# Activation halves side by side: one 512-column matmul for each high weight tile in a decoder trunk

## The diff under test

The high and low halves of each activation tile are laid side by side, `[P, chunks, 2, SEQ]`. A `w_hi` tile is then multiplied once with 512 columns, to 512 columns of the bank, and a `w_lo` tile once with the 256 high columns, to the second 256 columns of the bank. Where a block is scaled by `rstd`, ScalarE first copies the second half of the bank to SBUF (`correction`), and VectorE adds it to the first half and then multiplies. Where a block goes to the residual, VectorE adds the first half and then the second. `unit_tokens` is left as it was.

```diff
-    in_hi = sb("in_hi", [P, DC, SEQ], F32R)
-    in_lo = sb("in_lo", [P, DC, SEQ], F32R)
+    inputs = sb("inputs", [P, DC, 2, SEQ], F32R)
+    in_hi, in_lo = inputs[:, :, 0, :], inputs[:, :, 1, :]
...
-                    o = acc[bank][:, m, 0:SEQ]
-                    pe.matmul(o, w_hi[:, s, kk, c], x_hi[:, k, :], start=(k == 0), stop=False)
-                    pe.matmul(o, w_hi[:, s, kk, c], x_lo[:, k, :], start=False, stop=False)
-                    mm = pe.matmul(o, w_lo[:, s, kk, c], x_hi[:, k, :], start=False, stop=(k == last_k))
+                    pe.matmul(acc[bank][:, m, :], w_hi[:, s, kk, c], x[:, k, :, :], start=(k == 0), stop=False)
+                    mm = pe.matmul(acc[bank][:, m, SEQ:2 * SEQ], w_lo[:, s, kk, c], x[:, k, 0, :],
+                                   start=False, stop=(k == last_k))
...
+        def take_correction(bank, const, i, stride, joined, first):
+
+            act.wait_ge(multiplied, RING + const + i * stride)
+            if not first:
+                act.wait_ge(halves_joined, joined - 1)
+            act.activation(correction[:, :, :], acc[bank][:, :, SEQ:2 * SEQ], ACT.Copy).then_inc(correction_ready, 1)
...
-            update(b).then_inc(x_updated, 1)
+            pair = residual[:, bass.ds(2 * b, 2), :]
+            dve.tensor_tensor(pair, pair, acc[bank][:, :, 0:SEQ], ALU.add).then_inc(x_main, 1)
+            dve.wait_ge(x_main, PAIRS * (stage - 1) + 1 + b)
+            dve.tensor_tensor(pair, pair, acc[bank][:, :, SEQ:2 * SEQ], ALU.add).then_inc(x_updated, 1)
             finish_pair(stage, b, g_column)
...
-        def scale_block(dst, bank):
-
-            return dve.tensor_tensor(dst, acc[bank][:, :, 0:SEQ], two_wide(rstd), ALU.mult)
+        def scale_block(dst, bank, joined):
+
+            dve.wait_ge(correction_ready, joined)
+            dve.tensor_tensor(dst, acc[bank][:, :, 0:SEQ], correction[:, :, :], ALU.add).then_inc(halves_joined, 1)
+            dve.wait_ge(halves_joined, joined)
+            return dve.tensor_tensor(dst, dst, two_wide(rstd), ALU.mult)
```

More of the change, by code:

```diff
@@ L66 @@
 UNITS = U_DOWN[1] + PAIRS * OUT_UNITS
+J_FOX = 0
+J_GU = [J_FOX + 3 * PAIRS]
+J_DIFF = J_GU[0] + 2 * FFN_BLOCKS
+J_GU.append(J_DIFF + 2 * PAIRS)
 B_FOX = 0
@@ L129, in trunk @@
     rstd = sb("rstd", [P, SEQ])
-    rstd_col = sb("rstd_col", [P, TT])
     square_sum = sb("square_sum", [P, 2, SEQ])
@@ L135, in trunk @@
     mean_sq = sb("mean_sq", [P, 2, SEQ])
-    small = sb("small", [P, 32])
-    scaled = sb("scaled", [P, 4])
+    small = sb("small", [P, 16])
+    rstd_col, scaled = small[:, 6:8], small[:, 9:13]
     bias_tile = sb("bias_tile", [P, 2, SEQ])
+    correction = sb("correction", [P, 2, SEQ])
     region = top[0]
-    heads_hi = sb("heads_hi", [P, DC, SEQ], F32R)
-    heads_lo = sb("heads_lo", [P, DC, SEQ], F32R)
+    heads = sb("heads", [P, DC, 2, SEQ], F32R)
+    heads_hi, heads_lo = heads[:, :, 0, :], heads[:, :, 1, :]
     rows16_at = top[0]
@@ L176, in trunk @@
     top[0] = region
-    hidden_hi = sb("hidden_hi", [P, FC, SEQ], F32R)
-    hidden_lo = sb("hidden_lo", [P, FC, SEQ], F32R)
+    hidden = sb("hidden", [P, FC, 2, SEQ], F32R)
+    hidden_hi, hidden_lo = hidden[:, :, 0, :], hidden[:, :, 1, :]
     g_pad = sb("g_pad", [P, 2, SEQ + 2])
@@ L213, in trunk @@
     x_updated = sem("x_updated")
+    halves_joined = sem("halves_joined")
+    correction_ready = sem("correction_ready")
+    x_main = sem("x_main")
     squared = sem("squared")
@@ L379, in _, with unit_features @@
         pe.wait_ge(const_ready, 3)
-        def unit_features(const, i, stride, k0, nk, last_k, x_hi, x_lo, bank):
+        def unit_features(const, i, stride, k0, nk, last_k, x, bank):
             s = const % RING
@@ L485, in fox_pair @@
                     pe.wait_ge(drained, B_FOX + 4 * i - 1)
-                unit_features(u + j, i, FOX_UNITS, UK * j, UK, DC - 1, in_hi, in_lo, 0)
+                unit_features(u + j, i, FOX_UNITS, UK * j, UK, DC - 1, inputs, 0)
                 if first and j == 1:
@@ L501, in fox_pair @@
                     pe.wait_ge(drained, B_FOX + 4 * i)
-                unit_features(u + 4 + j, i, FOX_UNITS, UK * j, UK, DC - 1, in_hi, in_lo, 1)
+                unit_features(u + 4 + j, i, FOX_UNITS, UK * j, UK, DC - 1, inputs, 1)
                 if j == 0 and first:
@@ L527, in fox_pair @@
                     pe.wait_ge(drained, B_FOX + 4 * i + 1)
-                unit_features(u + 8 + j, i, FOX_UNITS, UK * j, UK, DC - 1, in_hi, in_lo, 0)
+                unit_features(u + 8 + j, i, FOX_UNITS, UK * j, UK, DC - 1, inputs, 0)
                 if j == 1:
@@ L565, in two_blocks @@
                                 pe.wait_ge(heads_ready, in0 + PAIRS)
-                        unit_features(u + b * UD + j, i, 2 * UD, UK * j, UK, DC - 1, heads_hi, heads_lo, b)
+                        unit_features(u + b * UD + j, i, 2 * UD, UK * j, UK, DC - 1, heads, b)
             two_blocks(0, True)
@@ L588, in hidden_block @@
                             pe.wait_ge(in_ready, PAIRS * stage + 2 * j + 2)
-                        unit_features(U_GU[layer] + g * UD + j, i, GU_UNITS, UK * j, UK, DC - 1, in_hi, in_lo, g)
+                        unit_features(U_GU[layer] + g * UD + j, i, GU_UNITS, UK * j, UK, DC - 1, inputs, g)
                     if first and g == 0:
@@ L607, in two_blocks @@
                             pe.wait_ge(hidden_ready, FFN_BLOCKS * layer + (k + nk + 1) // 2)
-                        unit_features(U_DOWN[layer] + b * OUT_UNITS + j, i, 2 * OUT_UNITS, k, nk, FC - 1, hidden_hi,
-                                      hidden_lo, b)
+                        unit_features(U_DOWN[layer] + b * OUT_UNITS + j, i, 2 * OUT_UNITS, k, nk, FC - 1, hidden, b)
                         k += nk
@@ L659, in diff_head @@
                     pe.wait_ge(in_ready, PAIRS * 2 + 2 * j + 2)
-                unit_features(u + j, i, DIFF_UNITS, UK * j, UK, DC - 1, in_hi, in_lo, 0)
+                unit_features(u + j, i, DIFF_UNITS, UK * j, UK, DC - 1, inputs, 0)
             if first:
@@ L667, in diff_head @@
                     pe.wait_ge(drained, B_DIFF + 3 * i - 1)
-                unit_features(u + 4 + j, i, DIFF_UNITS, UK * j, UK, DC - 1, in_hi, in_lo, 1)
+                unit_features(u + 4 + j, i, DIFF_UNITS, UK * j, UK, DC - 1, inputs, 1)
                 if j == 0 and first:
@@ L790, in fox_pair @@
                     norm(0)
+                if j == 3:
+                    take_correction(0, U_FOX + UD, i, FOX_UNITS, J_FOX + 3 * i + 1, first)
+                if j == 7:
+                    take_correction(1, U_FOX + 2 * UD, i, FOX_UNITS, J_FOX + 3 * i + 2, False)
+                if j == 11:
+                    take_correction(0, U_FOX + 3 * UD, i, FOX_UNITS, J_FOX + 3 * i + 3, False)
                 if j == 0 and not first:
@@ L858, in hidden_block @@
                         act.preload_act_table_set("gelu_and_others")
+                    if j == 3:
+                        take_correction(0, U_GU[layer] + UD, i, GU_UNITS, J_GU[layer] + 2 * i + 1, False)
+                    if j == 7:
+                        take_correction(1, U_GU[layer] + 2 * UD, i, GU_UNITS, J_GU[layer] + 2 * i + 2, False)
                     if j == 4:
@@ L922, in diff_head @@
                     norm(2)
+                if j == 3:
+                    take_correction(0, U_DIFF + UD, i, DIFF_UNITS, J_DIFF + 2 * i + 1, False)
+                if j == 7:
+                    take_correction(1, U_DIFF + 2 * UD, i, DIFF_UNITS, J_DIFF + 2 * i + 2, False)
                 if not first:
@@ L975, in two_wide, with residual_pair @@
             return row[:, None, :].to_broadcast((P, 2, SEQ))
-        def residual_pair(stage, b, g_column, update):
-            update(b).then_inc(x_updated, 1)
+        def residual_pair(stage, b, g_column, bank):
+            pair = residual[:, bass.ds(2 * b, 2), :]
+            dve.tensor_tensor(pair, pair, acc[bank][:, :, 0:SEQ], ALU.add).then_inc(x_main, 1)
+            dve.wait_ge(x_main, PAIRS * (stage - 1) + 1 + b)
+            dve.tensor_tensor(pair, pair, acc[bank][:, :, SEQ:2 * SEQ], ALU.add).then_inc(x_updated, 1)
             finish_pair(stage, b, g_column)
@@ L997, in finish_pair @@
             ins.then_inc(in_ready, 1)
[L999 to L1003, removed]
         def take_mean(sems, wide, n, epsilon):
@@ L1130, in fox_pair @@
                         norm(0)
-                    scale_block(q_raw[:, :, :], 0).then_inc(drained, 1)
+                    scale_block(q_raw[:, :, :], 0, J_FOX + 3 * i + 1).then_inc(drained, 1)
                 if j == 4 and first:
@@ L1140, in fox_pair @@
                 if j == 7:
-                    scale_block(k_raw[:, :, :], 1).then_inc(drained, 1)
+                    scale_block(k_raw[:, :, :], 1, J_FOX + 3 * i + 2).then_inc(drained, 1)
                 if j == 8:
@@ L1169, in fox_pair @@
                 if j == 11:
-                    scale_block(gate[:, :, :], 0).then_inc(drained, 1)
```

(13 more changed lines are left out.)

## The computation

```python
def trunk(x):                                # x: (1, 256, 2048)
    h = x
    for i in range(2):
        a_in = rms_norm(h, attn_norm[i])
        if i % 2 == 0:
            h = h + fox_attention(a_in, ...)   # w_in 2048 x (4*2048 + 16), w_out 2048 x 2048
        else:
            h = h + diff_attention(a_in, ...)  # w_in 2048 x (3*2048), w_out 2048 x 2048
        h = h + conv_ffn(rms_norm(h, ffn_norm[i]), ...)
    return rms_norm(h, final_norm)

def conv_ffn(h, w_in, conv_w, conv_b, w_out):  # w_in 2048 x (2*5632), w_out 5632 x 2048
    g, u = jnp.split(h @ w_in, 2, axis=-1)
    g = causal_depthwise_conv(g, conv_w) + conv_b
    return (jax.nn.gelu(g, approximate=False) * u) @ w_out
```

## Where the time went without the edit

| what | value |
|---|---|
| time, median of 3 runs | 2629.84 us (2629.80 to 2631.43) |
| profiled execution, span | 2633.3 us |
| TensorE matmuls, busy | 2504.8 us (95%) |
| TensorE weight loads, busy | 2466.3 us (94%) |
| VectorE busy | 1482.9 us (56%) |
| ScalarE busy | 1134.7 us (43%) |
| chain of waits | TensorE 84%, DMA 9%, VectorE 3%, ScalarE 2% |
| HBM read | 432.42 MB, 165 GB/s over the span |
| matmuls of line 389 (one for each triple) | 2176 + 1920 from the input tiles; 704 + 704 from `hidden`; 256 + 256 from `heads`; 6016 in all |
| mean of one such matmul in the profile | 280 to 300 ns |

### Its profile

The page is one execution under the profiler, slowest core; times in us unless marked ns, Lnnn a source line. Parts: engine busy times, 40 slices in busy tenths (PEclk is TensorE's granted clock), DMA queues, the critical chain, the costliest instruction groups (busy, mean ns, idle before and its releaser), DMA issues.

```text
span 2633.3 us, 51385 instructions
## 1 busy us (share of the span) xinstructions
PE 2504.8 (95%) x20195; PEld 2466.3 (94%) x20195; DVE 1482.9 (56%) x1787; ACT 1134.7 (43%) x1462; POOL 11.7 (0%) x21
## 2 busy tenths in 40 slices
PE   6879977899999999999999999979999999999997
PEld 5768976889999999999999999979999999999997
DVE  5536644555656666665555566546666566654443
ACT  3334433444544444444444344434544444444443
POOL 1000000000000000000000000000000000000000
PEclk8889988999999999999999999989999999999998
DMA  6988898765655556655566555545655655565553
GB/s 155 89 104 155 159 93 103 140 146 167 184 180 181 182 180 186 184 182 185 185 187 188 165 171 166 169 124 173 187 181 181 181 182 182 178 189 180 185 181 126
DMA packets 435142, 435.39 MB, mean 165 GB/s; under 512 B 15781, under 2 KB 434062, under 8 KB 434574
## 3 DMA queue, kind: packets, MB, share of 16 engines
q1 hardware_dynamic: 431520, 431.02, 62.3%
q0 software_dynamic: 672, 2.12, 0.3%
q10 hardware_dynamic: 2894, 1.46, 0.2%
HBM read 432.42 MB, written 2.12 MB: 165 GB/s over the span
## 4 chain that ended last, share of the span: by engine, by line
PE 84%; DMA 9%; DVE 3%; ACT 2%; issue 1%; ACTq 0%; DVEq 0%; SPq 0%
PE acc_even L389 13%; PE acc_even L390 13%; PE acc_even L391 13%; PE acc_odd L389 12%; PE acc_odd L390 12%; PE acc_odd L391 12%; DMA raw<-in_fox_w_in_dram 9%; DVE w_lo L970 2%; PE acc_even L402 1%; PE acc_even L403 1%; PE acc_even L404 1%; ACT w_hi L729 1%; PE acc_odd L403 0%; PE acc_odd L402 0%; PE acc_odd L404 0%
## 5 line engine op out<-in xcount | busy, mean ns | idle before, releaser
L970 DVE TENSOR_TENSOR w_lo<-raw,w_hi 128x1024 fp32r<-128x1024 f32 (+1 forms) x832 | 998.9, 1204 | 1005.4 <-ACT w_hi L729 998.6
L729 ACT ACTIVATE w_hi<-raw 128x1024 fp32r<-128x1024 f32 (+1 forms) x832 | 863.8, 1041 | 1137.2 <-PE acc_odd L391 473.0
L389 PE MATMUL acc_even<-in_hi,w_hi 128*128 128x256 f32 x2176 | 631.7, 290 | 19.8 <-DVE w_lo L970 16.8
L390 PE MATMUL acc_even<-in_lo,w_hi 128*128 128x256 f32 x2176 | 624.6, 287 | 0.0
L391 PE MATMUL acc_even<-in_hi,w_lo 128*128 128x256 f32 x2176 | 624.3, 287 | 0.0
L389 PE MATMUL acc_odd<-in_hi,w_hi 128*128 128x256 f32 x1920 | 554.5, 289 | 0.6 <-DVE w_lo L970 0.6
L390 PE MATMUL acc_odd<-in_lo,w_hi 128*128 128x256 f32 x1920 | 547.0, 285 | 0.0
L391 PE MATMUL acc_odd<-in_hi,w_lo 128*128 128x256 f32 x1920 | 546.7, 285 | 0.0
L389 PEld LDWEIGHTS acc_even<-in_hi,w_hi 128*128 128x128 f32 x2176 | 427.2, 196 | 25.1 <-issue 11.3
L390 PEld LDWEIGHTS acc_even<-in_lo,w_hi 128*128 128x128 f32 x2176 | 427.1, 196 | 2.8 <-issue 2.8
L391 PEld LDWEIGHTS acc_even<-in_hi,w_lo 128*128 128x128 f32 x2176 | 426.6, 196 | 0.0
(11 more groups left out here) (169 smaller groups left out, 3107.5 us busy)
## 6 DMA issues: line engine op xcount, KB each, us to landing
raw<-in_ffn_w_in_dram SPq DMA_DIRECT2D x352, 512.0 KB, 4.4
raw<-in_fox_w_in_dram SPq DMA_DIRECT2D x128, 512.0 KB, 8.1
raw<-in_ffn_w_out_dram SPq DMA_DIRECT2D x128, 512.0 KB, 3.5
raw<-in_diff_w_in_dram SPq DMA_DIRECT2D x96, 512.0 KB, 3.6
raw<-in_ffn_w_out_dram SPq DMA_DIRECT2D x64, 384.0 KB, 3.2
raw<-in_fox_w_out_dram SPq DMA_DIRECT2D x32, 512.0 KB, 4.4
raw<-in_diff_w_out_dram SPq DMA_DIRECT2D x32, 512.0 KB, 4.3
x_rows<-in_x_dram SPq DMA_DIRECT2D x1, 2048.0 KB, 8.8
```

The lines of the kernel that those rows point to most:

```text
L389: pe.matmul(o, w_hi[:, s, kk, c], x_hi[:, k, :], start=(k == 0), stop=False)
L390: pe.matmul(o, w_hi[:, s, kk, c], x_lo[:, k, :], start=False, stop=False)
L729: act.activation(w_hi[:, s, 0:nk, :], raw[:, s, 0:nk, :], ACT.Copy).then_inc(hi_ready, 1)
L970: dve.tensor_tensor(w_lo[:, s, 0:nk, :], raw[:, s, 0:nk, :], w_hi[:, s, 0:nk, :].bitcast(F32), ALU.subtract).then_inc(lo_ready, 1)
```

## On the chip

The edit saved 3.0% of the run time.

| what | before | after |
|---|---|---|
| time, median | 2630.31 us (2629.8 to 2631.43) | 2547.9 us (2545.2 to 2553.94) |
| ratio to before, with its 95% interval | | 0.970 (0.9678 to 0.9721) |
| profiled execution, span | 2633.3 us | 2552.3 us |
| TensorE matmuls, number | 20195 | 14179 |

What follows compares the result with a forecast made beforehand. The prediction took TensorE to bound the kernel after the first 600 us, and loads as well in the FoX input projection. Its terms were 2630 - 145 (matmuls) + 8 (handovers and tail) = 2493 us, range 2455 to 2565 us.

Steps and rivals of the forecast that it cites:

- TensorE as the bound behind FoX: After the first 600 us TensorE bounds the kernel, busy for all of 300 us with a DMA share of 0.59.
- the small cost of the drains: Added ScalarE copies and VectorE passes, about 80 and 110 us busy, cost some 8 us at stage handovers and the tail.
- main term: Merged matmuls: a triple falls from 360 to 333 ns, 27 ns less, giving 140 us over 5,248 triples behind FoX's input projection.
- I take it to be the weight load of about 120 ns, which 213 ns hide and 107 ns do not.: At the full clock, 256-column matmuls wait on weight loads and cost 120 ns; 512-column ones hide them and cost 213 ns.
- the first alternative: All triples: the excess is a fixed 13 ns per change of weights, a triple costs 347 ns, about 2565 us; no chance given.
- 5 us expected: FoX input projection, 768 triples: the loads keep most of the matmuls' gain, so only 5 us were counted.
- The 8 us allowed for handovers: Added drain passes are felt only at handovers between stages and the tail, some 8 us in all.
- The strongest way to be slower: 512 columns cost two times 120 ns, added VectorE passes delay splits TensorE needs: 2740 us; chance of any slower result 0.03.

## Review

### Why the prediction came near, and which steps failed

The prediction was 2493 us, with a range of 2455 to 2565 us; 2547.9 us lies in it, but the gain was put at 137 us and is 82 us. The direction, TensorE as the bound behind FoX and the small cost of the drains were right. The size of the main term was not, because its mechanism was not. That the time still fell into the range is luck: the FoX stage gave 24 us more than was counted, for a reason that the prediction did not have, and without them the time would have been about 2572 us.

**The main cause.** The change takes away one matmul of three, and with it a fixed 13.3 ns at the full clock. Three 256-column matmuls took 360.0 ns (320 ns of columns and three times 13.3 ns), one of 512 and one of 256 take 346.7 ns (320 ns and twice 13.3 ns). A gate and up projection has 1,408 such triples: 1,408 times 13.3 ns are 18.7 us, and each of the two got shorter by 18.7 us, from 507.7 to 489.0 us. All stages behind FoX together gave 55 us. The FoX stage gave another 29 us, most of them because slow stretches of its loads moved (below), and 3 us were lost before the first product. With the w_hi product split again into two, and layout and drains as changed, the ratio to the kernel before was 0.9998 (0.9977 to 1.0018). So both parts of the gain come with the merged matmul, and layout and drains move the time by no more than that interval, some 6 us, lets through.

**The step that failed: "I take it to be the weight load of about 120 ns, which 213 ns hide and 107 ns do not."** By it the 512-column matmul would cost its 213 ns of columns and nothing more; it costs 226.7 ns. The step counted 27 ns for each triple, 140 us behind FoX. Those stages gave 55 us. The evidence for it was that a 256-column matmul has no excess at the half clock (213 ns for 256 columns at 1.2 GHz). That is also what a fixed part that exists only at the full clock looks like, so the row could not tell the two apart. With w_lo at 512 columns as well, starts were 226.7 ns apart where hidden loads would give 213.3. Whether the fixed part belongs to the matmul or to the load of its weights stays open, as each matmul has a load of its own. The Trainium skill, "TensorE: Matmul & The Clock Gate", section "Wait — 56ns, not 53.3ns?", states that matmuls of N columns, back to back, start exactly N / 1.2 GHz apart at the lower clock, and N / 2.4 GHz plus a fixed cost of about 2.5 ns at the full one. The form agrees with this trace (213.3 ns for 256 columns at the half clock, 120.0 ns at the full one), but the fixed cost here is 13.3 ns; the measurement decides. The prediction had this case as the first alternative, a fixed 13 ns at each change of weights and 2565 us; the time came 17 us below that.

**There is a floor, but 256 columns do not stand on it.** With w_lo cut to 128 columns a pair still took 340 ns. That leaves 113 ns for the short matmul if the long one takes its 227 ns. The prediction's idea of a weight load that short matmuls do not hide fits this; it took the 120 ns of a 256-column matmul for that time. The section "LDWEIGHTS (loading the stationary operand)" of the same page of the Trainium skill puts a load at P / 1.2 ns for P columns, by which 128 columns are an estimated 106.7 ns. The trace of this kernel has one load start 0.10 us after the last, and the 113 ns are near it too, but no run here isolates the load.

**The down projections gave less than the fixed part says.** 13.3 ns for each of the 5,248 triples behind FoX would be 70 us, not 55. In a down projection the three starts were 117.3 ns apart before, not 120.0, so a triple took 352 ns, and the pair afterwards 346.6 ns: 5.4 ns for 704 triples are 3.8 us, and the first of them gave 3.7 us. The two make up 11 of the 15 us that are missing; the two output projections and differential attention, with 2 us each, are the rest. The prediction used 120 ns for all stages, from rows of one. Why these starts were closer is open.

**FoX: 5 us expected, 29 us measured.** The prediction took the loads to bound this stage and so allowed its own matmuls little, and the runs agree with that: with three matmuls put back in this stage alone the kernel still ran at 0.9724 of the time before, and with the merged matmul in this stage alone at 0.9983 (0.9964 to 1.0001), about 5 us less. But the loads were not the same before and after. The kernel before has two bouts, from 100 to 180 and from 340 to 420 us, in which a DMA share of 1.02 moves 85 to 96 GB/s. In the changed kernel the slow stretches come at 20 to 90 and 290 to 360 us, with 91 to 99 GB/s at a share of 0.62 to 0.65, and the stage takes 526 instead of 555 us. With the matmuls split again only outside the stage the bouts were back in their old place, and the stage took 537.6 us; split again only inside it, on the same chip, 516.7 us. So 21 us of this stage depend on code that is not in it. Which property it is, the size of the program (40 instruction packets against 31) or where things lie in memory, stays open.

**The drains: nearly nothing, as expected.** 128 ScalarE copies of 0.58 us and 160 VectorE passes of about 0.69 us were added, 185 us of engine time. With these passes taken out (and the second half of the sum left out) the ratio was 0.9694 (0.9646 to 0.9742) against 0.970 with them, and the gate and up projections took 489.0 us both ways. The 8 us allowed for handovers can be neither seen nor excluded within that interval. **The strongest way to be slower** (512 columns at twice 120 ns and drains on the path, 2740 us) did not come: 512 columns take 227 ns.

### What to carry to other kernels

Where matmuls that share their weights stand side by side, join their moving columns: in this kernel each one saved gave back a fixed part, 13.3 ns at the full clock (5.4 ns in the down projections), nothing at the half clock, and little where loads bound the stage. Work out the pair before you build: columns over clock plus the fixed part, and look for the fixed part in two shapes, not one, as a single shape cannot tell a fixed part from a load that is not hidden. Passes of engines with time to spare cost next to nothing here, as one bank is drained while the other one fills. And compare stage by stage: a gain in a stage that loads bound may come from code elsewhere.

### What the runs showed of the hardware that was not expected

- At the full clock a float32r matmul of 256 or 512 columns, each with its own weights, started 13.3 ns later than its columns need where `inputs` feeds it (120.0 and 226.7 ns; pair 346.7 ns), at the half clock 0 ns later (213.3 ns for 256 columns). Fed from `hidden` the distances were 117.3 and 233.3 ns, which is open.
- Cutting the second matmul of a pair from 256 to 128 columns saved only 6.7 ns (346.7 to 340.0 ns).
- Which matmuls stand outside the FoX stage moved its stretches of slow loads, changed their DMA share (1.02 against 0.61 to 0.67, both at 83 to 99 GB/s), and changed its length, from 516.7 to 537.6 us on one chip.
